# Turning the feed-forward rows: transfers of SP's queue in place of TensorE, scale and shift in place on VectorE

**Profile.** How to read it: one execution, slowest core, us unless ns; L and a number is a source line. 1 busy time by engine, 2 the same in 40 slices (tenths; PEclk the granted TensorE clock), 3 DMA queues, 4 the chain that set the end, 5 groups by cost and what they waited for, 6 DMA issues and landing times.

```text
span 924.6 us, 13870 instructions; the slowest of 8 cores (916.4 to 924.6 us)
## 1 busy us (share of the span) xinstructions
PE 865.8 (94%) x4839; PEld 422.9 (46%) x4930; DVE 401.6 (43%) x792; ACT 371.0 (40%) x698; POOL 135.4 (15%) x162
## 2 busy tenths in 40 slices
PE   2489999999999997999999999999999999999996
PEld 1255456555444443444444444444444444444442
DVE  1257746666444353546544415433324323243112
ACT  3362356666724455854533422333223322333101
POOL 3242047887400010000010000000000000000000
PEclk9999999999999999899999999999999999999999
DMA  9999969960696278252599943200132002210021
GB/s 175 213 241 157 138 89 140 140 92 2 80 207 98 73 154 187 92 114 91 97 197 206 210 112 114 69 1 24 69 114 69 1 24 92 90 46 1 1 92 69
DMA packets 53029, 96.60 MB, mean 104 GB/s; under 512 B 2768, under 2 KB 34912, under 8 KB 52960
## 3 DMA queue, kind: packets, MB, share of 16 engines
q0 software_dynamic: 37520, 42.99, 33.3%
q1 hardware_dynamic: 15440, 52.70, 16.9%
HBM read 121.89 MB, written 16.79 MB: 150 GB/s over the span
## 4 chain that ended last, share of the span: by engine, by line
PE 82%; DMA 8%; DVE 3%; issue 2%; POOL 2%; ACT 2%; SPq 0%; DVEq 0%; ACTq 0%; POOLq 0%
PE ps L874 23%; PE ps L910 21%; PE ps L804 10%; PE ps L609 7%; PE ps L826 5%; PE ps L815 5%; DMA xf<-x 3%; PE ps L894 3%; DMA ada_s<-ada_w 3%; PE ps L664 2%; PE ps L598 2%; DMA stE<-x1d 1%; DMA x1d<-xs 1%; PE ps L642 1%; DVE hT L1157 1%
## 5 line engine op out<-in xcount | busy, mean ns | idle before, releaser
L910 PE MATMUL ps<-w,hidden 128*128 128x512 bf16 x876 | 193.8, 379 | 2.1 <-DVE tmp L1312 1.1
L874 PE MATMUL ps<-h2T,w 128*128 128x512 bf16 x753 | 165.5, 379 | 0.8
L910 PEld LDWEIGHTS ps<-w,hidden 128*128 128x128 bf16 x896 | 87.3, 98 | 104.9 <-issue 1.1
L1370 DVE TENSOR_TENSOR hidden<-relu 128x512 bf16<-128x512 f32 x128 | 87.7, 691 | 108.2 <-ACT relu L1105 108.2
L1105 ACT ACTIVATE relu<-ps 128x512 f32<-128x512 f32 x128 | 76.4, 597 | 137.6 <-PE ps L874 126.5
L874 PEld LDWEIGHTS ps<-h2T,w 128*128 128x128 bf16 x768 | 75.1, 98 | 90.6
L1034 ACT ACTIVATE junk<-ps 128x1024 bf16<-128x1024 f32 x32 | 32.7, 1023 | 189.5 <-PE ps L910 119.8
L1307 DVE RECIPROCAL stat<-stat 128x1 f32<-128x1 f32 x32 | 5.2, 164 | 198.7 <-ACT stat L1037 198.7
L804 PE MATMUL ps<-hT,gate_b 128*128 128x512 bf16 x250 | 61.4, 387 | 5.3 <-DVE esc L1338 4.8
L1062 ACT ACTIVATE esc<-ps,cc 128x512 f32<-128x512 f32 x64 | 42.2, 685 | 50.0 <-PE ps L804 49.8
L804 PE MATMUL ps<-hT,gate_a 128*128 128x512 bf16 x252 | 60.1, 379 | 0.2
(11 more groups left out here) (164 smaller groups left out, 1039.8 us busy)
## 6 DMA issues: line engine op xcount, KB each, us to landing
w<-w_ff POOLq DMA_DIRECT2D x16, 1024.0 KB, 17.5
xs<-x1d SPq DMA_DIRECT2D x24, 512.0 KB, 4.0
xf<-x SPq DMA_DIRECT2D x16, 512.0 KB, 9.4
xs<-x SPq DMA_DIRECT2D x16, 512.0 KB, 4.7
x1d<-xs SPq DMA_DIRECT2D x16, 512.0 KB, 3.0
out<-xs SPq DMA_DIRECT2D x16, 512.0 KB, 2.9
ada_s<-ada_w POOLq DMA_DIRECT2D x4, 1024.0 KB, 21.6
adaA<-ada_w POOLq DMA_DIRECT2D x4, 1024.0 KB, 11.5
```

The costliest lines, as they stand in the source:

```text
L874: ins = eng.matmul(ps[:, 4 + f % 2, :], lhsT=w1[s_][:, k, fo:fo + 128], rhs=h_t[:, k, :], start=k == 0, stop=k == 7)
L910: ins = eng.matmul(ps[:, yb + half, :], lhsT=hidden[f // 8][:, f % 8, tl * 128:(tl + 1) * 128], rhs=w2[s_][:, f % 4, half * 512:(half + 1) ...
L1370: eng.tensor_tensor(out=hidden[f // 8][:, f % 8, :], in0=relu_sc[min(b, 1)][f % 2][:], in1=relu_sc[min(b, 1)][f % 2][:], op=ALU.mult).then ...
```

**Old kernel.**

| what | before |
|---|---|
| profiled execution, its own time | 926.18 us |
| its span, slowest core (all cores) | 924.6 us (916.4 to 924.6) |
| TensorE busy | 865.8 us, 94% |
| DVE, ACT, POOL busy | 401.6, 371.0, 135.4 us |
| chain that ended last | PE 82%, DMA 8%, DVE 3% |
| mean granted TensorE clock, 325 to 400 us (mixer block 2 lies here) | 0.95 |
| the same, 400 to 809 us | 1.00 |
| TensorE transposes of normed rows (L598, xn and xnE) | 128 of 128x128 |

**Computes.**

```python
h = rmsnorm(x, mix_pre_g) * (1 + sc_m) + sh_m            # x: 2048 tokens x 1024 on each core
y = mixer(h)                                             # pooling + retention, two gates, w_out
x = x + gt_m * rmsnorm(y, mix_post_g)
h = rmsnorm(x, ffn_pre_g) * (1 + sc_f) + sh_f            # these rows are turned: h2
y = square(relu(h @ w_ff1)) @ w_ff2                      # 1024 -> 4096 -> 1024
x = x + gt_f * rmsnorm(y, ffn_post_g)
```

**Patch.** Each of the 16 turns becomes one transposing transfer on SP's queue, from the normed row straight to h2T (`turned`); it is placed among SP's loads and stores. The transposes on TensorE and the evacuations on ACT and DVE go away. DVE applies scale and shift in place on a whole block (`shifted`, 8 operations of 128x512). POOL asks for w2 slabs 0 and 2 at later gates, each on its own count, and for w2 slab 6 once block 0 is turned.

```diff
+            def turned(n):
+                b, tl = n // 4, n % 4
+                q.wait_ge(sem["dve_xn"], n + 1)
+                if tl == 0 and b > 1:
+                    q.wait_ge(sem["pe_f1"], 32 * (b - 1))
+                dst = h2E if b == 0 else h2T[b % 2]
+                src = XN0[tl] if b == 0 else xn[tl % 2]
+                eng.dma_start_transpose(out=dst[:, :, tl * 128:(tl + 1) * 128], in_=src[:]).then_inc(sem[f"h2t{n % 2}"], 16)
...
                 if 3 <= t <= 6:
                     early(t - 3)
+                if 4 <= t <= 6:
+                    turned(t - 4)
                 res_store(("m", t), x1_d)
+                if t == 7:
+                    turned(3)
...
+                    turned(4)
                     prep(1, 2)
+                    turned(5)
                     prep(1, 3)
                     res_store(("f", 0), out_d)
                     res_store(("f", 1), out_d)
+                    turned(6)
+                    turned(7)
                     residual(("f", 2), x1_d, out_d)
                     residual(("f", 3), x1_d, out_d)
                     continue
+                if nxt:
+                    turned(b * 4 + 4)
+                    turned(b * 4 + 5)
                 residual(("f", b * 4), x1_d, out_d)
                 if nxt:
                     prep(b + 1, 2)
                 residual(("f", b * 4 + 1), x1_d, out_d)
                 if nxt:
                     prep(b + 1, 3)
+                    turned(b * 4 + 6)
                 residual(("f", b * 4 + 2), x1_d, out_d)
+                if nxt:
+                    turned(b * 4 + 7)
                 residual(("f", b * 4 + 3), x1_d, out_d)
...
             w1_load(1)
+            q.wait_ge(sem["pe_gate"], 38)
             q.wait_ge(sem["pe_br"], 32)
             w2_load(0)
+            q.wait_ge(sem["pe_gate"], 43)
             w2_load(2)
...
-            q.wait_ge(sem["pe_h2"], 4)
+            q.wait_ge(sem["h2t0"], 32)
+            q.wait_ge(sem["h2t1"], 32)
             w2_load(6)
...
-                    if b == 3 and dc % 2 == 0:
-                        early_back(dc // 2)
...
-                        if b == 3:
-                            q.wait_ge(sem["dve_h2"], dc // 2 + 1)
                         w_out(t, 6)
...
-                    if b < 3 and tl < 2:
-                        h2_back(b + 1, tl)
-                    elif b < 3 and tl == 2:
-                        h2_back(b + 1, 2)
-                        h2_back(b + 1, 3)
...
-                q.wait_ge(sem["pe_h2"], b * 4 + tl - 1)
+                q.wait_ge(sem[f"h2t{s_}"], 16 * (b * 2 + tl // 2))
                 f_front(b * 4 + tl, (xp if b == 1 else xs)[s_], xn[s_], (4 + tl) * 3)
...
+            def shifted(b, c0, c1):
+                h_t = h2E if b == 0 else h2T[b % 2]
+                q.wait_ge(sem["h2t0"], 32 * b + 32)
+                q.wait_ge(sem["h2t1"], 32 * b + 32)
+                for c in range(c0, c1):
+                    ins = eng.tensor_scalar(out=h_t[:, c, :], in0=h_t[:, c, :], scalar1=af[:, c:c + 1],
+                                            scalar2=sf[:, c:c + 1], op0=ALU.mult, op1=ALU.add)
+                return ins
...
+                    if b == 3 and 2 <= dc < 6:
+                        ins = shifted(0, dc * 2 - 4, dc * 2 - 2)
+                        if dc == 5:
+                            ins.then_inc(sem["dve_h2"], 1)
...
                     if nxt and tl < 2:
-                        prep_back(b + 1, tl)
                         f_back(b * 4 + 6 + tl, rows[tl % 2], xn[tl % 2])
                     elif nxt and tl == 2:
-                        prep_back(b + 1, 2)
-                        prep_back(b + 1, 3)
+                        shifted(b + 1, 0, 8).then_inc(sem["dve_h2"], 1)
```

More of the change, by code:

```diff
@@ L93 @@
     "dve_bn pool_gn dve_gn act_gsq act_on pe_oT dve_ro pool_fin pe_fin act_crow pe_fold act_fold "
-    "pe_gate pe_br pe_y pe_h2 pe_f1 act_esc act_ysq act_yrt act_relu act_h2 act_fsq act_frt "
+    "pe_gate pe_br pe_y pe_f1 act_esc act_ysq act_yrt act_relu act_fsq act_frt "
     "dve_e dve_mg dve_yrs dve_ytmp dve_y dve_frs dve_xn dve_h2 dve_hid "
-    "wbp wbr ga0 ga1 gb0 gb1 wo0 wo1 scr0 scr1 coef0 coef1 stE xp0 xp1 xs0 xs1 xo0 xo1 "
+    "h2t0 h2t1 wbp wbr ga0 ga1 gb0 gb1 wo0 wo1 scr0 scr1 coef0 coef1 stE xp0 xp1 xs0 xs1 xo0 xo1 "
     "w1_0 w1_1 w1_2 w1_3 w1_4 w1_5 w1_6 w1_7 w2_0 w2_1 w2_2 w2_3 w2_4 w2_5 w2_6 w2_7"
@@ L828, in w_out @@
                 ins.then_inc(sem["pe_y"], 1)
[L830 to L834, removed]
             for b in range(NB):
@@ L862, in ff1 @@
                 h_t = h2E if b == 0 else h2T[b % 2]
-                q.wait_ge(sem["dve_h2"], b * 4 + 4)
+                q.wait_ge(sem["dve_h2"], b + 1)
                 for f in range(32):
@@ L913, in ff2 @@
                 ins.then_inc(sem["pe_y"], 1)
[L915 to L919, removed]
             for b in range(NB):
@@ L949, in x_front @@
                                scale=1.0 / D, bias=epsb[:]).then_inc(sem["act_rt"], 1)
[L951 to L955, removed]
             for t in range(4):
@@ L1045, in f_front @@
                                scale=1.0 / D, bias=epsb[:]).then_inc(sem["act_frt"], 1)
-            def h2_evac(n, bank, dst):
-                q.wait_ge(sem["pe_h2"], n + 1)
-                evac3(psb(bank), dst, af, sf, "act_h2")
             for b in range(NB):
@@ L1070, in act_program @@
                         f_front(tl, stE, XN0[tl], (4 + tl) * 3)
-                    if b == 3 and dc % 2 == 0:
-                        tl = dc // 2
-                        h2_evac(tl, 6, lambda c: h2E[:, c, tl * 128:(tl + 1) * 128])
                     if b and dc % 2:
@@ L1115, in act_program @@
                 if nxt:
-                    prep_back(b + 1, 0)
                     prep_front(b + 1, 2)
@@ L1120, in act_program @@
                 if nxt:
-                    prep_back(b + 1, 1)
                     prep_front(b + 1, 3)
                 y_front(NT + b * 4 + 2, 0, 30)
-                if nxt:
-                    prep_back(b + 1, 2)
-                    prep_back(b + 1, 3)
                 y_front(NT + b * 4 + 3, 2, 33)
@@ L1185, in shift @@
                 q.wait_ge(sem["dve_am"], 3)
[L1187 to L1191, removed]
             def pooled(t):
@@ L1356, in dve_program @@
                         y_back(t, ("m", t), 6, coef_m, "coef0")
[L1358 to L1361, removed]
             for b in range(NB):
```

**Outcome.** Run time went down by 1.3%.

The changed kernel takes 914.24 us (median of 4 runs, 912.92 to 914.99) beside 926.46 us before in the same comparison: ratio 0.9867, 95% interval 0.985 to 0.9884, so 12.2 us less. The profiled execution took 914.99 us at a span of 913.5 us.

A forecast was written before the change was run, and what follows sets the result against it. The prediction took TensorE to bound the kernel where the change acts. From 926.3 us it took 7.2 for transposes and 4 for the mixer stall, and added 2 for the last turns: 917 us, range 908 to 938.

The forecast's parts named there:

- TensorE bounds the feed-forward blocks, and its transposes are time on the path: Feed-forward blocks: matmuls follow without a wait; sixteen groups of eight transposes at 0.45 us go, 7.2 us less.
- The evacuations that ACT and DVE lose lie off the path: At the turns: the evacuations taken from ACT and DVE lie off the path; no time was counted for them.
- The stall in mixer block 2, where slab transfers held up a load: Mixer block 2: stall and slow clock cost about 8.5 us; slabs asked for one by one give back 4 us.
- The last turn of blocks 2 and 3 must land and be scaled before ff1 starts: End of feed-forward blocks: transfer 5 to 6 us, DVE 2 to 3, within 8.4 us; fits or misses by 1, costing 2.
- The sum: Whole kernel: 926.3 - 7.2 - 4 + 2 = 917 us.
- The strongest way to slower: ff1 of blocks 2 and 3: 12 us transfers cost 7 us waits each plus slow clock; mixer gain lost; about 940 us.

**Why the prediction was right.**

It said 917 us, range 908 to 938, faster; 914.2 us were measured, against 926.5 before. The main cause is twofold, and the halves are nearly equal. On the median core 5.8 us came from asking for the w2 weight slabs one by one, which kept them from delaying a store and a load on which TensorE had waited in mixer block 2; 6.3 us came from TensorE no longer turning the rows.

- **TensorE bounds the feed-forward blocks, and its transposes are time on the path.** Right. The forecast was 16 groups of eight transposes x 0.45 us = 7.2 us; 6.3 us came. With the same transposes put back as idle work, while the transfers did the real turns, the kernel took 920.5 us, 6.3 more than the 914.2 of the change. The 0.9 us too many: the forecast had TensorE's matmuls follow one another without a wait, but in block 0 two groups had been done while TensorE had to wait for DVE anyway, and that wait grew from 0.9 to 1.8 us. A group's price was read from one place in the stream and applied to all sixteen.
- **The evacuations that ACT and DVE lose lie off the path.** Right: ACT's busy time fell from 371.0 to 354.2 us and DVE's from 401.6 to 391.9, and with TensorE alone kept busy the feed-forward blocks took what they had taken before.
- **The stall in mixer block 2, where slab transfers held up a load: 4 us of 8.5 would come back.** The mechanism was right and the term mis-sized twice. The 8.5 us were read from a core with one of the longest stalls; that core got 7.7 us back, the median core 5.8 us. And all of it came back: with the later slab requests alone the mixer's stage was 5.8 us shorter on the median core (kernel 920.8 us), and with the turns alone, the slabs asked for together, waits of 1.1 to 6.5 us were there again (921.1 us). The transposing transfers in the same queue, for which the forecast took a share off, brought no stall of TensorE in the changed kernel. The two errors partly cancel, so that 4 us came near 5.8 is in part luck. The forecast also left out half of the way by which the slabs delayed TensorE. It spoke of two slabs beside the load; three had been asked for at once, and a store of x1 ahead of the load took 9.1 to 11.1 us to land before the load took 9.8 to 12.2. With the slabs one by one they took 2.6 to 4.2 and 4.4 to 5.2.
- **The last turn of blocks 2 and 3 must land and be scaled before ff1 starts; it just fits or misses by 1 us, twice: 2 us.** It fitted, with 1.8 us to spare. The transfer was put at 5 to 6 us from the loads and stores of twice its bytes; it took 3.9 with the store ahead of it. DVE's eight operations took 2.67 us, inside the 2 to 3 of the forecast. The Trainium skill, page "Advanced Engine Details and Errata", section "X-Bar Transpose (TRN2)", says that transposing transfers are as fast as regular ones. The trace does not bear that out for one of this size: 256 KB landed in a median of 3.6 us and 512 KB of plain store in 2.9. But the last turn was quick enough.
- **The sum.** -7.2 - 4 + 2 = -9.2 us was forecast; -6.3 - 5.8 + 0 = -12.1 us was measured. Two terms too cautious and one too large gave 917 for 914.2.
- **The strongest way to slower**, a transposing transfer of 12 us that makes ff1 wait, was a real edge though it was not reached: with the last turn some 4.5 us later in two blocks, ff1 waited 4.1 to 5.0 us in all and the kernel took 920.2 us. The forecast put 3 to 4 us of slow clock behind each of its waits of 7 us; behind these shorter waits, of 2.0 to 2.8 us, it was 1.7 us, and on each core behind only one of the two.

**What to carry to other kernels.**

Where TensorE is the bound, price work on it by the time that it takes in the stream, and move it off even to a slower path if that path ends in time; read from the trace how much later it could end, because the time beyond it is lost in full. The Trainium skill, page "VectorE: DVE Perf Modes", section "The three transpose paths", gives 390 ns on TensorE and 1309 ns by DMA for 128x128, and the page's section "Rules for kernel authors" prefers TensorE where PSUM will do as the destination. As to which is quicker the trace agrees (eight blocks: 0.45 us of TensorE's stream, a median of 3.6 us to landing). The kernel before went by PSUM, with evacuations off the path, and the slower path was still 6.3 us better, for its time ran beside TensorE's. And look at who else asks for transfers when a load is late: two waits in POOL's program were worth about as much (5.8 us) as the whole rebuilt turn (6.3 us).

**What the runs showed of the hardware.**

In quiet stretches SP needs 1.2 to 1.5 us to issue one transposing transfer, where a plain store takes it 0.34 us; where the queue was busy it took up to 7.5 us, and in that time SP issued nothing else. A turn of 256 KB lands in 3.0 to 4.8 us in the quiet stretches; in the mixer it took 5.3 to 6.0 us, and 9.4 us just behind the request of a slab; beside the slab transfer of block 0 it took 12.9 and 13.1 us. All of these are of the changed kernel's profiled core. The packets under 512 B rose from 2768 to 19664, by 16896, which is 1056 for each of the 16 turns.

A plain transfer on SP's queue is slowed by slab transfers that POOL asks for: some 8 to 10 us after three of 1 MB had been asked for at once, a store of 512 KB took 9.1 to 11.1 us by core; the same store took 2.6 to 4.2 us where one had been asked for. One slab is enough to slow a store issued right behind its request (9.3 us, 1.5 us behind it, on core 2 of the kernel with the slab requests alone), but then the load that follows is quick again (4.2 us, not 9.8 to 12.2).

DVE's scale and shift in place takes 2.67 / 8 = 0.33 us for 128x512 from SBUF. The evacuation that it replaced took nearly as much (5 operations in 1.35 us, 0.27 us each in the stream, a mean of 335 ns for one) for 128x128 from PSUM.

TensorE's clock fell from 2.4 to 1.2 GHz behind some idle times of about 2.1 us and not behind others: with the last turn made later, core 0 fell at the end of block 1 after 2.07 us of idle time and core 1 did not after 2.24 us. On all eight cores it fell behind one of the two waits, of 2.05 to 2.77 us, and not behind the other, of 2.09 to 2.28 us. So the length of the wait does not tell them apart; what does was not tried.
